# Attention keys and queries by seven block products, modulation turns moved in the second layer, and a reordered head loop in the last part

**Trace summary.** How to read it: one execution, slowest core, us unless ns; L and a number is a source line. 1 busy time by engine, 2 the same in 40 slices (tenths; PEclk the granted TensorE clock), 3 DMA queues, 4 the chain that set the end, 5 groups by cost and what they waited for, 6 DMA issues and landing times.

```text
span 2331.1 us, 29055 instructions
## 1 busy us (share of the span) xinstructions
PE 2256.4 (97%) x11638; PEld 1827.1 (78%) x11638; DVE 1384.0 (59%) x2512; ACT 491.7 (21%) x1063; POOL 243.5 (10%) x165
## 2 busy tenths in 40 slices
PE   7999999999999999999999999999999989989998
PEld 5888587799768885877998655588888877767987
DVE  5764334745746443367876777775566457666455
ACT  1222220110011223201110265321200023343200
POOL 0000001331000000013420000000000001001442
PEclk9999999999999999999999999999999999999999
DMA  9883438545576534475765411433433324345552
GB/s 393 278 312 109 161 116 311 205 152 182 187 262 184 195 128 144 158 265 207 207 217 180 168 37 37 154 109 127 154 128 122 112 91 163 127 163 180 152 184 82
DMA packets 179764, 398.70 MB, mean 171 GB/s; under 512 B 21168, under 2 KB 25648, under 8 KB 176560
## 3 DMA queue, kind: packets, MB, share of 16 engines
q1 hardware_dynamic: 136736, 285.03, 35.2%
q0 software_dynamic: 24080, 93.69, 11.2%
q10 hardware_dynamic: 18816, 18.12, 2.5%
HBM read 395.71 MB, written 1.11 MB: 170 GB/s over the span
## 4 chain that ended last, share of the span: by engine, by line
PE 90%; DVE 6%; ACT 1%; issue 1%; DMA 1%; SPq 0%; DVEq 0%; ACTq 0%
PE bank L571 88%; DVE arena L2103 3%; PE bank L569 2%; DVE arena L2109 2%; DMA arena<-in_w_ada 1%; ACT arena L1431 1%; DVE arena L2106 1%; ACT arena L1434 0%; DVE junk L2109 0%; DVE arena L2241 0%; ACT L1431 0%; DVE arena L3057 0%; SPq L3219 0%; DVE arena L2172 0%; DVE arena L2182 0%
## 5 line engine op out<-in xcount | busy, mean ns | idle before, releaser
L571 PE MATMUL bank<-arena 128*128 128x256 f32 (+5 forms) x11054 | 2188.7, 366 | 40.1 <-DVE arena L2103 17.4
L571 PEld LDWEIGHTS bank<-arena 128*128 128x128 f32 (+2 forms) x11054 | 1757.3, 189 | 455.2 <-issue 240.6
L2103 DVE TENSOR_TENSOR arena<-arena 128x1024 f32<-128x1024 f32 (+7 forms) x543 | 456.0, 854 | 223.7 <-PE bank L571 185.6
L1431 ACT ACTIVATE arena<-arena 128x512 f32<-128x512 f32 (+5 forms) x427 | 213.6, 521 | 812.7 <-DVE arena L2103 463.1
L2109 DVE SCALAR_TENSOR_TENSOR arena<-arena 128x1028 f32<-128x1028 f32 (+6 forms) x367 | 309.6, 860 | 100.9 <-DMA arena<-in_w_ada 81.8
L2103 DVE TENSOR_TENSOR arena<-arena,bank 128x256 f32<-128x256 f32 (+2 forms) x326 | 150.1, 485 | 157.2 <-PE bank L571 147.5
L3297 POOL DMA_DIRECT2D arena<-in_w_ada x88 | 62.7, 713 | 1707.7 <-DVEq L2118 1686.9
L1434 ACT ACTIVATE arena<-bank 128x512 f32<-128x512 f32 (+1 forms) x179 | 97.8, 599 | 423.9 <-PE bank L571 392.7
L2103 DVE TENSOR_TENSOR arena<-bank,arena 128x512 f32<-128x512 f32 (+2 forms) x95 | 60.4, 645 | 162.7 <-PE bank L571 145.7
L1431 ACT ACTIVATE arena<-bank 128x256 f32<-128x256 f32 (+1 forms) x121 | 50.2, 432 | 502.3 <-PE bank L571 501.6
L2109 DVE SCALAR_TENSOR_TENSOR arena<-bank,arena 128x254 f32<-128x254 f32 (+2 forms) x184 | 78.1, 469 | 71.7 <-PE bank L569 33.9
(11 more groups left out here) (37 smaller groups left out, 221.4 us busy)
## 6 DMA issues: line engine op xcount, KB each, us to landing
arena<-in_w_ada POOLq DMA_DIRECT2D x88, 1028.0 KB, 6.3
arena<-in_w_in SPq DMA_DIRECT2D x84, 1024.0 KB, 7.7
arena<-in_w SPq DMA_DIRECT2D x56, 1024.0 KB, 7.2
arena<-in_w_mlp_in SPq DMA_DIRECT2D x32, 1024.0 KB, 7.4
arena<-in_w_mlp_out SPq DMA_DIRECT2D x32, 1024.0 KB, 6.3
arena<-in_w_gla SPq DMA_DIRECT2D x12, 1024.0 KB, 7.4
arena<-in_w_ada SPq DMA_DIRECT2D x16, 514.0 KB, 19.6
arena<-in_w_a SPq DMA_DIRECT2D x8, 1024.0 KB, 7.0
```

The costliest lines, as they stand in the source:

```text
L571: ins = nc.tensor.matmul(out, lhsT, rhs, start=start, stop=stop)
L1431: return nc.scalar.activation(out, x, f, **kw)
L2103: return V.tensor_tensor(out, x, y, op)
```

**Old kernel.**

| what | value |
|---|---|
| time, median of 2 runs | 2331.01 us (2330.06 to 2331.95) |
| the profiled execution | 2333.44 us, its span 2331.1 us |
| PE busy | 2256.4 us (97%) |
| PE weight loads busy (they overlap PE) | 1827.1 us (78%) |
| DVE busy | 1384.0 us (59%) |
| ScalarE (ACT) busy | 491.7 us (21%) |
| GpSimd (POOL) busy | 243.5 us (10%) |
| chain that ended last: PE, DVE | 90%, 6% |
| 182 to 250 us, inside layer 0's query and key panels: PE, DVE busy | 68.00 us, 30.54 us |
| 825 to 895 us, the same stage of layer 1: PE, DVE busy | 70.00 us, 25.34 us |
| 1990 to 2112 us: what PE waited for (transposes L569, products L571) | DVE L2106 3.2 us, "issue" 2.7 us, DVE L2109 1.8 us |

**Reference program.**

```python
def mixer(u, w_in, ...):
    z = u @ w_in                       # (256 x 1024) @ (1024 x 10768)
    qk_m, v_m, o_m, gate_m, qkv_a, gates_br = jnp.split(z, idx, axis=-1)
    y_a = mlstm_branch(qk_m, v_m, o_m, gate_m, b_gates, conv_w, conv_b, gn_w) @ w_a
    y_b = dilated_attention(qkv_a, slopes).astype(u.dtype) @ w_b
    g_a, g_b = jnp.split(gates_br, 2, axis=-1)
    return (jax.nn.sigmoid(g_a) * y_a + jax.nn.sigmoid(g_b) * y_b) @ w_out

# first block, each of 2 layers:
#   ada = silu(c) @ w_ada[l] + b_ada[l]       (six vectors, the "modulation")
#   h = layer_norm(ALPHA * h + g1 * mixer(h * (1 + sc1) + sh1))
#   h = layer_norm(ALPHA * h + g2 * swiglu(h * (1 + sc2) + sh2))
# last part: o = bidir_gated_scan(q, v, k, decay...)   4 heads of key width 128, value width 256
#   o = rms_norm(o, g_norm) * silu(out_gate);  y = o @ w_o
```

**Change tried.** Four things change.

- Queries and keys: each of the six panels is computed from seven block products (8 matmuls of 128 columns each, 56 in all) instead of 32 matmuls of 256 columns. GpSimd makes two weight sums for each panel and DVE two (128x1024 each); DVE makes four token sums once in a layer; ScalarE drains product 1; DVE adds the other six products (first_sum and product_sums, seven operations of 128x256 float32). The decay weights of the mLSTM head are taken out of the mini into an earlier place of the same panel.
- Modulation turns of the second layer: one turn after each of panels 1 to 5 of queries and keys and after each pair of attention slots, four among the mixing products (ten before), three among the up products (six before).
- Head loop of the last part: PE's gate product `gz_(h + 2)` moves from the end of the head to its beginning, `gh(h - 1)` moves behind the GA products, DVE's `decays` and `magnitudes` and ScalarE's `biased` and `decays` move, and the gain of head h-1 is taken in head h.
- The output projection after the loop starts on six of its eight input tiles before the last head's output is in place.

```diff
+                def aqk(p, i):
...
+                    key = f"AQ {p} {i}"
+                    ps = open_tile(key)
+                    if i in (4, 5, 6, 7):
+                        pe.wait_ge(dve_done, DV.at(f"A x{i}"))
+                    if i in (5, 7):
+                        pe.wait_ge(aqk_sums_made, aqk_made(l, p, i))
+                    if i in (6, 3):
+                        pe.wait_ge(dve_done, DV.at(f"AQ {p} w{i}"))
+                    for e in range(2):
+                        for k in range(KH):
+                            mm(ps[:, e * P:e * P + P], w[:, k, e * P:e * P + P], x[:, k, :], start=(k == 0), stop=(k == KH - 1),
+                               done=key if e and k == KH - 1 else None)
+
                 for p in range(6):
                     w = panel()
-                    for n in range(2):
-                        feature_tiles(f"AQK {2 * p + n}", w, n, UT)
-                        for h, s in minis(2 * p + n):
-                            pe_mini(h, s)
+                    for i in (1, 2, 4, 5):
+                        aqk(p, i)
+                    for h, s in minis(2 * p):
+                        pe_mini(h, s)
+                    for i in (7, 6, 3):
+                        aqk(p, i)
                     release(w)
+                    for h, s in minis(2 * p + 1):
+                        pe_mini(h, s)
...
-                if h:
-                    gh(h - 1)
+                if h + 2 < G_HEADS:
+                    gz_(h + 2)
                 pe.wait_ge(dve_done, DV.at(f"gprep {h}"))
...
+                if h:
+                    gh(h - 1)
                 for b in range(2):
                     pe.wait_ge(act_done, AC.at(f"KK {h} {b} drained"))
...
+            pe.wait_ge(dve_done, DV.at("GH 2 drained"))
+            out_part("mix 0 0", w0, 0, range(6))
             gh(G_HEADS - 1)
+            out_part("mix 1 0", w1, 0, range(6))
             pe.wait_ge(dve_done, DV.at("GH 3 drained"))
...
+                for p in range(6):
+                    key = f"AQ {p}"
+                    dve.wait_ge(aqk_sums_made, aqk_made(l, p, 7))
+                    panel_sums(key, aqk_first[l] + 2 * p, 6, f"{key} 1", aqk_sum)
+                    panel_sums(key, aqk_first[l] + 2 * p, 3, f"{key} 2")
+                    first_sum(key, aqk_blocks(p), lambda i: aqk_tile(p, i))
+                    if p < M_HEADS:
+                        decay_weights(p)
+                    for h, s in minis(2 * p):
                         dve_mini(h, s)
+                    for _ in product_sums(key, aqk_blocks(p), lambda i: aqk_tile(p, i)):
+                        pass
+                    for h, s in minis(2 * p + 1):
+                        dve_mini(h, s)
+                    if l == DEPTH - 1 and p:
+                        beside_mix(1)
...
+            def aqk_sums(l, p):
...
+                nc.gpsimd.tensor_tensor(aqk_sum, a21, a22, ALU.add).then_inc(aqk_sums_made, 1)
+                pool.wait_ge(aqk_sums_made, aqk_made(l, p, 5))
+                nc.gpsimd.tensor_tensor(a21, a11, a21, ALU.subtract).then_inc(aqk_sums_made, 1)
...
-UP_TURNS = (1, 3, 4, 6, 7, 9)
+UP_TURNS = (3, 5, 7)
```

More of the change, by code:

```diff
@@ L69 @@
 ADA_NEXT = list(range(8))
-UP_TURNS = (1, 3, 4, 6, 7, 9)
+UP_TURNS = (3, 5, 7)
+FIRST_UP_JOB = 51
 UP_AFFINE = (2, 5, 8)
@@ L281, in program @@
         up_sums_made, gv_sums_made = sem("up_sums_made"), sem("gv_sums_made")
+        aqk_sums_made = sem("aqk_sums_made")
         mlp_sums_made = sem("mlp_sums_made")
@@ L468, in program, with aqk_made, aqk_blocks, aqk_tile @@
                     for l in range(2) for w in ("w_mlp_in", "w_mlp_out", "w1", "w2", "w_gla") if l == 0 or w != "w_gla"}
+        aqk_first = {l: min(n for n, j in enumerate(half_panels()) if j[:2] == (l, "w_in") and j[4] == COL_A) for l in range(DEPTH)}
+        aqk_sum = area(M["VA"] + 2048, KH, 2 * P)
+        aqk_tokens = {i: area(M["GROW"] + KH * P * j, KH, P) for j, i in enumerate((5, 6, 7, 4))}
+        def aqk_made(l, p, i):
+            return 2 * (6 * l + p) + (1 if i == 5 else 2)
+        def aqk_blocks(p):
+            x = (AQ if p < 3 else AK)[:, 4 * (p % 3):4 * (p % 3) + 4, :]
+            if p == 3:
+                return {(i, m): x[:, 2 * i - 2:2 * i, P * (m - 1):P * m] for i in (1, 2) for m in (1, 2)}
+            x = x.rearrange("p a (r s) -> p a r s", r=RES)
+            s = P // RES
+            return {(i, m): x[:, 2 * i - 2:2 * i, :, s * (m - 1):s * m] for i in (1, 2) for m in (1, 2)}
+        def aqk_tile(p, i):
+            ps = tile(f"AQ {p} {i}")[:, :2 * P]
+            if p == 3:
+                return ps.rearrange("p (a b) -> p a b", a=2)
+            return ps.rearrange("p (a s r) -> p a r s", a=2, r=RES)
         def quarters(n, kh=KH):
@@ L768, in _ @@
                     release(w)
+                def aqk(p, i):
+                    q = quarters(aqk_first[l] + 2 * p)
+                    w, x = {1: (q[0], up_x[0]), 2: (q[1], up_x[2]), 4: (q[3], aqk_tokens[4]), 5: (aqk_sum, aqk_tokens[5]),
+                            7: (q[2], aqk_tokens[7]), 6: (q[0], aqk_tokens[6]), 3: (q[1], up_x[3])}[i]
+                    key = f"AQ {p} {i}"
[10 more added lines that the diff above has]
+                               done=key if e and k == KH - 1 else None)
                 for p in range(6):
                     w = panel()
-                    for n in range(2):
-                        feature_tiles(f"AQK {2 * p + n}", w, n, UT)
-                        for h, s in minis(2 * p + n):
-                            pe_mini(h, s)
+                    for i in (1, 2, 4, 5):
[4 more added lines that the diff above has]
+                        aqk(p, i)
                     release(w)
+                    for h, s in minis(2 * p + 1):
+                        pe_mini(h, s)
                 def va(j, w):
@@ L789, in scores @@
                     if u == 0:
-                        for n in range(6, 12):
-                            pe.wait_ge(act_done, AC.at(f"AQK {n} drained"))
+                        pe.wait_ge(dve_done, DV.at("AQ 5 c12"))
                     for tt in range(NT):
@@ L1401, in _, with out_part @@
                            stop=(d == 1), done=f"GO {h}" if tt and d else None)
-                if h + 2 < G_HEADS:
-                    gz_(h + 2)
             feature_tiles("GG 3", wg, 1, UT2[:, :, :T])
             release(wg)
+            w0, w1 = panel(), panel()
+            out_tiles = {}
+            def out_part(key, w, tt, ks):
+                if ks[0] == 0:
+                    out_tiles[key] = open_tile(key)
+                for k in ks:
+                    mm(out_tiles[key][:, :PW], gOT[:, k, tt * P:tt * P + P], w[k][:, :PW], start=(k == 0), stop=(k == KD - 1),
+                       done=key if k == KD - 1 else None)
+            pe.wait_ge(dve_done, DV.at("GH 2 drained"))
+            out_part("mix 0 0", w0, 0, range(6))
             gh(G_HEADS - 1)
+            out_part("mix 1 0", w1, 0, range(6))
             pe.wait_ge(dve_done, DV.at("GH 3 drained"))
-            w0, w1 = panel(), panel()
-            token_tile("mix 0 0", w0, 0, gOT)
-            token_tile("mix 1 0", w1, 0, gOT)
+            out_part("mix 0 0", w0, 0, (6, 7))
+            out_part("mix 1 0", w1, 0, (6, 7))
             token_tile("mix 0 1", w0, 1, gOT)
@@ L1572, in _ @@
                     if n == 4:
-                        row_to_all(stage, "g1", 0)
                         act.wait_ge(decay_out, 16 * (l + 1))
                         act.dma_start(DR.rearrange("p h s -> p (h s)"), decay_rows[l].partition_broadcast(P)).then_inc(decay_in, 16)
-                for n in range(12):
-                    x, m = (AQ, n) if n < 6 else (AK, n - 6)
-                    if n == 6 and l == 0:
+                for p in range(6):
+                    if p == 3 and l == 0:
                         act.wait_ge(dve_done, DV.at("conds"))
[L1580 to L1590, removed]
+                    act.wait_ge(pe_done, PE.at(f"AQ {p} 1 full"))
+                    c, ps = aqk_blocks(p)[1, 2], aqk_tile(p, 1)
+                    for e in range(2):
+                        func(c[:, e], ps[:, e], ACT.Copy).then_inc(act_done, AC.drained(f"AQ {p} 1" if e else None))
+                    if p < M_HEADS:
+                        act_mini(p, 0)
+                    for h, s in minis(2 * p) + minis(2 * p + 1):
+                        if s:
+                            act_mini(h, s)
                 def va(n):
@@ L1630, in _ @@
                 va(0)
+                row_to_all(stage, "g1", 0)
                 exponentials_of(0)
@@ L2058, in _ @@
                     drain(f"KK {h} {b}", flat(gKK[:, 4 * b:4 * b + n, :])).then_inc(act_done, AC.drained(f"KK {h} {b}"))
-                if 0 < h < G_HEADS - 1:
-                    decays(h + 1)
                 act.wait_ge(pe_done, PE.at(f"GS0 {h} full"))
                 drain(f"GS0 {h}", flat(gS[:, 0, :, :])).then_inc(act_done, AC.drained(f"GS0 {h}"))
+                if h + 2 < G_HEADS:
```

(93 more changed lines are left out.)

**Estimate beforehand.** PE was taken to bound the kernel, with DVE under half busy in the panels. Gains of 15.5 + 3.5 + 5 less 3 for DVE made 21 us, so 2310 us, 8 times in 10 between 2302 and 2321.

**After the run.** Change in run time: +0.83%.

| kernel | median | range | ratio to before, 95% interval |
|---|---|---|---|
| before | 2332.62 us, 8 runs | 2329.53 to 2335.54 | |
| changed | 2352.27 us, 9 runs | 2347.03 to 2356.69 | 1.0083 [1.0072, 1.0095] |

The changed kernel is 20 us slower, where 21 us faster was forecast. Its profiled execution took 2346.38 us, a little less than any of the nine timed ones, with a span of 2344.6 us.

What follows compares the result with a forecast made beforehand.

Steps and rivals of the forecast that it cites:

- The matmul saving: Query and key panels: PE records per panel go from 13.73 us to 12.44 us, 1.29 us less, 15.5 us over twelve panels.
- the charge for DVE: Panels: DVE's added sums and additions, in its fixed work order, hold PE up now and then, costing about 3 us in all.
- Moved turns and head loop: Layer 1's up products and the last part's head loop with output projection start: idle PE time falls, 3.5 and 5 us.
- the 3.5 us forecast there: Up products of layer 1, 1050 to 1200 us: with half the turns gone, about 3.5 of 8.5 us PE idle return.
- 5 us were to go: Head loop and output projection start: of 7.8 us PE idle, about 5 us go with other work ahead of waits.
- The way to the other side: Twelve panels, at product 6's weight sum or HV: DVE holds PE 3 us or more each, over 36 us; no separate chance.

**Why the prediction was wrong.**

The main cause: the seven-product panels save matmul time, but they make PE wait for DVE and GpSimd inside a stage where it did not wait before. With the panels alone put back to 32 matmuls each, the kernel took 2328.6 us (0.9974 of before); with them it took 2352.27 us (1.0083). So the panels, meant to save 15.5 us less 3, cost about 25 us instead.

**The matmul saving (12 panels x 1.29 us = 15.5 us) was there, but was overspent.** PE's busy time fell by 13.7 us in spite of stretches at half clock. With DVE's backlog and GpSimd's sums cut away and the head's norm taken first, the kernel took 2316.56 us, 0.9934 of before. That is 12 us less than with the panels put back, so most of the saving then shows, though this run also leaves out work of DVE and GpSimd that the other one did.

**The step that failed is the charge for DVE, "about 3 us in all".** I compared sums of work, some 85 us of DVE work in 93 us of PE work in a layer, and took the rest for slack. Three things were missed.

- *DVE started late.* In layer 0, DVE was still at convolutions and modulation turns until 151 us, when PE, which stood at product 5 from 139 us on, had already reached the panels. In the kernel before, DVE was about as late (148.5 us) and PE did not wait, since the panels' results were drained by ScalarE alone. Now the first panel needs a GpSimd sum that stands, in GpSimd's order, behind a transfer that a DVE turn must free, and then a DVE sum: PE waited 7.4 + 2.9 us. With the eight turns among layer 0's convolutions cut short, these were 0 and 2.0 us, and the kernel took 13.5 us less (2338.82 us). Part of the lateness is not DVE's work: it had stood still 6.0 us for a transfer of `w_ada`. Taken off the sum's end at 146.3 us, that would leave some 1 to 2 of the 7.4 us, by an estimate from the trace; no run tests it alone.
- *DVE and GpSimd hold each other up.* I put DVE's operations down at their undisturbed durations. Beside GpSimd's weight sums a 128x1024 addition on DVE takes 2.86 us and not 1.23, and a 128x4 one 0.95 us and not 0.16: over 2 us in seven of the eight panels that make decay weights, and in two panels of each layer these stand ahead of the head's norm, which PE waits for. With GpSimd's sums cut short the two waits in layer 1 went from 6.4 and 5.4 us to 3.0 each, and the kernel took 14.1 us less (2338.13 us). DVE's busy time fell by 26 us in that run. The two cuts together took 27.6 us off (2324.72 us), so these are separate causes.
- *The order matters once there is room.* DVE makes the decay weights of the next head before the norm that PE waits for, and ScalarE takes that head's exponentials and a table load before the root that the norm needs (DVE waits 2.23 us for it). Swapping the order on both engines moved the wait to the next scores and gave 2.4 us, not told apart from nothing (2349.88 us); swapped with the other two causes cut away it gave 8.2 us more (2324.72 to 2316.56), with ratios of 0.9967 [0.9955, 0.9978] and 0.9934 [0.9913, 0.9955].

**TensorE's clock made each long wait dearer.** The changed kernel, around the wait of 5.33 us that ended at 195.34 us (columns: PE, weight loads, DVE, ScalarE, GpSimd busy, granted clock, DMA share, GB/s), then PE's rows behind that wait and behind one of 0.41 us:

```profile
188.00:192.00 4.00, 2.02 (x19) 1.82 (x17) 3.12 (x8) 1.87 (x6) 1.98 (x1) 1.00 0.00 0
192.00:196.00 4.00, 0.66 (x3) 0.69 (x4) 2.26 (x8) 1.42 (x2) 0.00 (x0) 0.77 0.00 0
196.00:200.00 4.00, 4.00 (x14) 3.44 (x13) 2.52 (x7) 0.60 (x1) 0.00 (x0) 0.50 0.74 242
...
197.08 18.06 PE L597 MATMUL bank<-arena 128*128 128x256 f32 x128
...
217.58 16.20 PE L597 MATMUL bank<-arena 128*128 128x256 f32 x128 [0.41 <-DVE arena L2160]
```

PE was idle, and the granted clock fell to 0.50 (1.2 GHz, the lower of the two levels). The eight transposes behind the wait took 1.94 us and not 1.07, and the 128 records behind them 18.06 us and not 16.20: 2.7 us in all. All four waits over 5 us in the panels were followed by such a stretch. Read in the same way each cost 1.9 to 2.7 us more; by this estimate some 9 us of the 25 are the clock's. The Trainium skill, "TensorE: Matmul & The Clock Gate", section "What's actually happening", has the same two levels, with the half rate after idle time; this trace agrees. The sum of the prediction had no term for it.

**The other terms were about right in kind.** Moved turns and head loop together were put at 8.5 us; with the panels put back they gave 0.26% (0.13 to 0.40), 6 us. In the changed kernel PE's idle time among the up products of layer 1, from 1050 to 1200 us, is 7.2 us, where it was 8.5; the 3.5 us forecast there was too much. In the head loop and behind it, from 1990 to 2130 us, PE was idle 10.3 us before and 8.4 us with the panels put back, where 5 us were to go.

**The way to the other side had been named** (DVE holding PE up for 3 us or more in each of the twelve panels, ending at 2345 us), but it was given almost no weight. In the trace it was fewer and longer waits, three of 5 to 6 us at heads' transposes and one of 10 us at the start, not one in every panel.

The Trainium skill, "GPSIMD Engine Reference", section "Key points", says that GpSimd shares its interfaces to the on-chip memory with VectorE, and that VectorE instructions contend when they have two inputs there or run in a mode that uses two ports. The trace agrees on the two inputs: the additions with two such inputs are stretched, and the reduction with one input beside the same sums kept its 1.22 us. But an operation with one tensor input and two elements was held as well (2.19 us, below); in which mode it ran, no run shows.

**What to carry to other kernels.**

Moving work from a matmul engine that never waits to engines that feed it back is not priced by comparing sums of busy time: follow the first instruction of the new stage back through every queue it now depends on, and ask how far behind those engines are at that moment. Price elementwise work at its duration beside the other engine's work, not alone, and add the half-clock stretch behind each wait of some 5 us, here 1.9 to 2.7 us. Where one fix only moves the wait, test it again with the others in place before dropping it: here a swap was worth nothing that could be measured alone, and 8 us behind two other cuts.

**What the runs showed of the hardware.**

The hold between DVE and GpSimd is more complete than I had expected. In the changed kernel, layer 0:

```profile
229.36 2.36 POOL L3352 TENSOR_TENSOR arena<-arena 128x1024 f32<-128x1024 f32 x1
229.54 0.20 ACT L1491 ACTIVATE arena<-arena 128x2 f32<-128x2 f32 x1 [7.72 <-DVE arena L2545]
229.54 2.19 DVE L2163 TENSOR_SCALAR arena<-arena 128x2 f32<-128x2 f32 x1
```

A DVE operation on two elements per partition, 0.17 us elsewhere, took 2.19 us: it began 0.18 us into GpSimd's sum and ended at 231.73 us, when the sum did (231.72). So here the small operation was not slowed in proportion to its data but held until GpSimd's whole instruction was over. It goes the other way too: GpSimd's sums took 3.38 and 3.22 us where DVE's additions ran beside them, and 2.36 where they did not. DVE operations that read PSUM and the reduction kept their durations beside the same sums.
